# Moving the next pair's gather, the second activation transposes and the first pair's bias products behind the first down slice

### What does this kernel compute?

```python
def moe_ffn(h, router_w, router_b, w_gate_up, b_gate_up, w_down, b_down):
    logits = (t @ router_w + router_b).astype(jnp.float32)
    top_vals, top_idx = lax.top_k(logits, TOP_K)
    top_w = jax.nn.softmax(top_vals, axis=-1)
    combine = jnp.sum(jax.nn.one_hot(top_idx, N_EXPERTS, dtype=jnp.float32) * top_w[..., None], axis=1)
    ...
    for e in range(N_EXPERTS):
        gu = t @ w_gate_up[e] + b_gate_up[e]
        gate = jnp.minimum(gu[:, ::2], SWIGLU_LIMIT)
        up = jnp.clip(gu[:, 1::2], -SWIGLU_LIMIT, SWIGLU_LIMIT)
        act = (up + 1.0) * gate * jax.nn.sigmoid(gate * SWIGLU_ALPHA)
        y = act @ w_down[e] + b_down[e]
        out = out + combine[:, e:e + 1] * y.astype(jnp.float32)
```

### What does the change do?

In every pair, the transposes of the second half of the activations and the gather for the next pair now stand behind the first down slice; the transposes of the first half are alone between the last gate slice and the first down slice. In the first pair, both halves of the bias products stand behind the first down slice too, around the gather, and VectorE's additions of them move behind its SwiGLU. The first pair is taken out of VectorE's loop for it.

```diff
-            def job_dve(job, pair):
+            def job_dve(job, pair, first=False):
...
-                scatter_out(4 * job + TT, 1)
+                if not first:
+                    scatter_out(4 * job + TT, 1)
...
                 for n in range(GU_BANKS):
                     swiglu(n)
+                if first:
+                    scatter_out(0, 0)
                 for b in range(2):
                     dve.wait_ge(gather_mm, 2 * job + 2 + b + 1)
...
+                if first:
+                    scatter_out(TT, 1)
                 scatter_out(4 * job + 2 * TT, 0)
 
-            scatter_out(0, 0)
-            with dve.Fori(0, PAIRS) as i:
+            job_dve(0, 0, first=True)
+            with dve.Fori(1, PAIRS) as i:
                 job_dve(i, i)
...
                     pe.wait_ge(bdn_in, 16)
+                    pe.wait_ge(actT_ready, DN_SLICES)
...
-            def scatter_back(job, d):
+            def scatter_back(job, d, scattered=None):
...
                     pe.wait_ge(actT_ready, DN_SLICES * (job + 1))
+                    if scattered is not None:
+                        pe.wait_ge(scat_read, scattered)
...
                     pe.wait_ge(act_ready, 4 * job + 2 * s + 2)
-                    pe.wait_ge(scat_read, 4 * job + TT + s + 1)
+                    if not first:
+                        pe.wait_ge(scat_read, 4 * job + TT + s + 1)
...
                     last.then_inc(slice_done, 1)
-                    if first and s < N_OUT:
-                        down_bias(s)
-                    elif s == 0:
+                    if s == 0 and not first:
                         scatter_back(job, 1)
...
-                pe.wait_ge(oneh_ready, job + 2)
-                pe.wait_ge(gu_read, 4 * job + 2)
-                gather_half(0)
                 act_transposes(0)
-                gather_half(1)
-                act_transposes(1)
                 for s in range(DN_SLICES):
...
-                        last = down(s, d, (lambda: scatter_back(job, 0)) if ends and d == 1 else None)
+                        last = down(s, d, (lambda: scatter_back(job, 0, 2 * TT if first else None)) if ends and d == 1 else None)
...
                     if s < DN_SLICES - 1:
                         last.then_inc(slice_done, 1)
+                        act_transposes(1)
+                        pe.wait_ge(oneh_ready, job + 2)
+                        pe.wait_ge(gu_read, 4 * job + 2)
+                        if first:
+                            down_bias(0)
+                        gather_half(0)
+                        gather_half(1)
+                        if first:
+                            down_bias(1)
```

### Where does the old version spend its time?

The page is one execution under the profiler, slowest core; times in us unless marked ns, Lnnn a source line. Parts: engine busy times, 40 slices in busy tenths (PEclk is TensorE's granted clock), DMA queues, the critical chain, the costliest instruction groups (busy, mean ns, idle before and its releaser), DMA issues.

```text
span 1183.2 us, 13684 instructions
## 1 busy us (share of the span) xinstructions
PE 1089.6 (92%) x5153; PEld 523.4 (44%) x5153; DVE 333.2 (28%) x777; ACT 248.5 (21%) x479; POOL 73.5 (6%) x126
## 2 busy tenths in 40 slices
PE   6899998989999989898989898989898989898988
PEld 5778887554343424242434343424243434343433
DVE  4668766133121303030303030212121212121212
ACT  4686764101010101010101010101010101010101
POOL 4623501000000000000000000000000000000000
PEclk8999999989999999999999999999999999999999
DMA  9744533959999999999999999999999999999995
GB/s 328 244 137 160 178 129 131 412 207 389 426 427 427 429 428 427 429 429 428 429 428 428 429 429 427 430 428 429 429 427 429 429 428 429 429 428 429 428 428 213
DMA packets 48182, 442.21 MB, mean 374 GB/s; under 512 B 5340, under 2 KB 6536, under 8 KB 22968
## 3 DMA queue, kind: packets, MB, share of 16 engines
q1 hardware_dynamic: 46688, 437.37, 88.7%
q0 software_dynamic: 1392, 4.38, 1.3%
q10 hardware_dynamic: 72, 0.06, 0.0%
HBM read 440.69 MB, written 1.10 MB: 373 GB/s over the span
## 4 chain that ended last, share of the span: by engine, by line
PE 60%; DMA 33%; DVE 2%; issue 2%; ACT 2%; POOL 1%; SPq 1%; POOLq 0%; ACTq 0%
PE bank L1368 34%; PE bank L1149 22%; DMA ring<-in_expert_w_gate_up 17%; DMA slot<-in_expert_w_gate_up 15%; PE bank L1154 1%; PE bank L1397 1%; POOL ss L550 1%; POOL rs L551 1%; SPq L417 1%; ACT ring_r L602 0%; DMA g_rows<-in_attn_norm_g 0%; DMA bt<-bias_line 0%; ACT e L685 0%; PE bank L1405 0%; DVE e L904 0%
## 5 line engine op out<-in xcount | busy, mean ns | idle before, releaser
L1368 PE MATMUL bank<-ring,r_k 128*64 128x512 f32 x2304 | 522.5, 606 | 51.7 <-DMA ring<-in_expert_w_gate_up 48.6
L1368 PEld LDWEIGHTS bank<-ring,r_k 128*64 128x64 f32 x2304 | 174.6, 139 | 373.1 <-issue 371.2
L1368 PE MATMUL bank<-slot,r_k 128*64 128x512 f32 x768 | 171.8, 595 | 16.5 <-DMA slot<-in_expert_w_gate_up 12.9
L1097 DVE TENSOR_TENSOR xres<-xres,bank 128x512 f32<-128x512 f32 x68 | 46.8, 688 | 396.2 <-PE bank L1149 396.2
L1368 PEld LDWEIGHTS bank<-slot,r_k 128*64 128x64 f32 x768 | 60.3, 137 | 121.2 <-issue 121.2
L1103 DVE TENSOR_SCALAR slot<-bank 128x256 f32<-128x256 f32 x64 | 27.2, 425 | 298.4 <-PE bank L1368 298.4
L1149 PE MATMUL bank<-ring_r,xres_r 128*128 128x512 f32 (+1 forms) x416 | 103.8, 391 | 3.4 <-ACT ring_r L602 3.4
L784 ACT ACTIVATE pT<-bank 128x256 f32<-128x256 f32 x16 | 6.1, 384 | 416.3 <-PE bank L1426 416.3
L1149 PEld LDWEIGHTS bank<-ring_r,xres_r 128*128 128x128 f32 x416 | 75.2, 191 | 18.5 <-issue 4.5
L1149 PEld LDWEIGHTS bank<-pT,yb 128*128 128x128 f32 x544 | 68.4, 201 | 14.0 <-issue 13.0
L1149 PE MATMUL bank<-pT,yb 128*128 128x128 f32 x544 | 72.8, 289 | 1.0 <-DVE pT L1057 1.0
(11 more groups left out here) (167 smaller groups left out, 634.4 us busy)
## 6 DMA issues: line engine op xcount, KB each, us to landing
ring<-in_expert_w_gate_up SPq DMA_DIRECT2D x96, 2048.0 KB, 26.8
ring<-in_expert_w_down SPq DMA_DIRECT2D x46, 2048.0 KB, 26.9
slot<-in_expert_w_gate_up SPq DMA_DIRECT2D x30, 2048.0 KB, 26.9
slot<-in_expert_w_down SPq DMA_DIRECT2D x16, 2048.0 KB, 26.9
ring<-in_w_in SPq DMA_DIRECT2D x11, 2048.0 KB, 9.2
bt<-bias_line POOLq DMA_DIRECT2D x16, 256.0 KB, 3.8
ring<-in_w_out SPq DMA_DIRECT2D x2, 2048.0 KB, 8.5
slot<-in_expert_w_gate_up SPq DMA_DIRECT2D x4, 1024.0 KB, 15.6
```

The lines of the kernel that those rows point to most:

```text
L1097: nc.vector.tensor_tensor(xs, xs, Z[t][:, :], ALU.add).then_inc(scat_read, 1)
L1368: last = nc.tensor.matmul(ps[half, :], lhsT[:, k, half], chunk_row(c + a, r, c0), start=start, stop=stop)
```

### What were the times without the change?

| | |
|---|---|
| median of 3 runs | 1184.95 us (1184.82 to 1185.43) |
| profiled execution: its own time | 1185.08 us |
| its span | 1183.2 us |
| TensorE busy | 1089.6 us (92%) |
| DMA moved | 442.21 MB, mean 374 GB/s |
| granted clock, mean | 0.984 |
| TensorE waits for `ring` and `slot` chunks, from 340 us on | 48.6 + 12.9 us |

### What was expected?

The prediction took the kernel as bound by the weight stream, with time movable only at the stream's gaps and after the last landing: 1184.95 - 1.3 (stream) + 0.4 (tail) = 1184.1 us, range 1182.9 to 1185.8.

### Did it help?

The changed kernel takes 1189.63 us by median (1187.64 to 1190.93), against 1185.45 us of the kernel before on the same chips. The profiled execution took 1189.22 us, its span 1187.5 us (4.3 us above the span before).

A forecast was written before the change was run, and what follows sets the result against it.

The forecast's parts named there:

- -1.3 us for the stream: Weight stream: the first-pair gap falls from 2.6 to 0.7 us and a new gap of about 0.6 us opens; net -1.3 us.
- +0.4 us for the tail: After the last landing: TensorE stalls about 0.9 us before the first down slice, swallowing the 0.52 us wait; adds 0.4 us.
- the inside of the later pairs is worth nothing while the stream runs full: From the second pair on, rearranging TensorE's work inside a pair gains nothing; the queue moves about 428 GB/s without a gap.
- The idle time: From the second pair on: TensorE is idle some 4 us of the 58.7 us a pair takes.
- the old gap of 2.6 us at 272 us would shrink to 0.7: First pair: without 1.9 us of bias products ahead of the second gate slice, loads issue 1.9 us earlier; gap 0.7 us.
- would open a new gap of 0.6 us: First pair's end: stream runs dry near 311.6, loads need 1.8 us from issue to flow; new gap about 0.6 us.
- The sum let the first pair end 0.9 us later: First pair, bias products back before its second down slice: it ends at 310.4 us, against 309.5 before.
- the added stall would pull the clock down in the last pair: Last pair: down slices run partly at the lower clock after the last landing, about 1187.5 us; chance of slower 0.09.

### Why was the prediction wrong?

**What decided the time.** The change made the kernel 0.29% (3.4 us) slower for two reasons of like size. First, the tail (what follows the landing of the last weights), 2.0 to 2.1 us: in the last pair TensorE cannot start the first down slice before its chunks land, and the gather and second transposes (4.4 us), which used to fill that wait, now come after the slice, when the last chunks are already about to land. The last down slice starts 2.1 us behind the landing of its chunks, where it had waited 0.52 us for them before. With the new order in the later pairs alone the kernel took 1187.74 us, 1.0015 times the kernel before, with the slice 1.96 us late; with the gather of these pairs split, half of it ahead of the first down slice, the slice was 0.04 us late and the time 0.9996 of before. Second, the weight stream, 1.4 us: the second down slice of the first pair ends 3.6 us later, the loads it releases are issued late, and the stream has a gap of 3.5 us there, more than the 2.0 us that the closing of the old gap gives back. With the new order in the first pair alone the kernel took 1.0016 times the kernel before. With both eased (half of the gather ahead of the bias products in the first pair, half of it ahead of the first down slice in the later ones) it was 0.9994 (0.9982 to 1.0006). Of the prediction's sum, -1.3 us for the stream and +0.4 us for the tail, the runs made +1.4 and +2.1.

**That the inside of the later pairs is worth nothing while the stream runs full: right.** The stream's length, from the first pair to the last landing, was within 0.3 us of before in the kernel that had the new order in the later pairs only, though some of its pairs have a new wait of up to 1.0 us for the ScalarE copy and others new waits of up to 2.3 us for chunks. The idle time was put at some 4 us a pair; with the clock at full it is 6.1 us (58.70 - 52.58 in one pair of the kernel before), which alters nothing here.

**That the old gap of 2.6 us at 272 us would shrink to 0.7: right.** It measured 0.6 us. The loads are issued once the second gate slice ends, and without bias products in front of it that came 1.9 us sooner. In the kernel before, the queue stood empty for 1 us (window, busy us of PE, PEld, DVE, ACT, POOL, then clock, DMA share, GB/s):

```profile
272.00:273.00 1.00, 1.00 (x4) 0.47 (x3) 0.00 (x0) 0.00 (x0) 0.00 (x0) 1.00 0.00 0
```

The two loads that ended this were issued behind the slice, which ended at 272.29 us; in the next microsecond the rate was 229 GB/s. The Trainium skill ("DMA: Bandwidth & Descriptors", section "Anatomy of one DMA — SWDGE (gpsimd) path") says that DMA engines do not wait on semaphores and that the wait happens at the issuing sequencer. The traces agree: the rate falls to 0 GB/s at 272 us before, and after the change to 16 GB/s from 314 to 315 us, each time until the load that a late slice held back was issued.

**That the bias products, put back ahead of the second down slice, would open a new gap of 0.6 us: a step that failed by its size, 3.5 us.** The sum let the first pair end 0.9 us later; it ended 3.56 us later, and the 2.6 us between these two are nearly all of what the gap has too much. Two terms were missing. The change makes the bias products wait for the ScalarE copy of the second transposes (the added wait for `actT_ready` is in the diff), and TensorE idles 0.78 us for it a second time. And the gather behind them ran partly at half clock, 5.56 us instead of 3.93. Both figures are measured, but why the clock fell there stays open. With half the gather ahead of the bias products the first pair was 2.34 us shorter and the gap 1.1 us, near the forecast. So the net of the stream came out as +1.4 us, not -1.3 us. With the bias products nearly gone (8 columns instead of 512) the stream was 1.5 us ahead of before: that is what the move could give if the work had not come back in a worse place.

**That the tail would lose 0.4 us, from a stall of 0.9 us less the 0.52 us waited before: the step that failed in its reasoning, 2.1 us.** It let the first down slice start as soon as the ScalarE copy was done, 1.4 us behind the start of the transposes. But its own chunks were not there. The trace of before could tell this: the last gate slice was itself released by a landing, at 1148.21, the landings are 9.8 us apart (58.7 us for six), so the chunks of the first down slice landed near 1158, while TensorE in the new order would be ready for it 1.4 us behind the end of the last gate slice (1155.2 us), near 1156.7. The wait was invisible in the list of waits because the gather covered it, and a wait that is covered shows in no row. After the change it is there: 13.5 us in 6 waits for `in_expert_w_down`.

**That the added stall would pull the clock down in the last pair, so that its down slices run partly at the lower level: it did not happen there.** The down slices of the last pair took 7.09 and 5.37 + 1.94 us, at a granted clock of 1.00. A stretch of half clock fell ahead of them instead: in the profiled execution the last gate slice took 8.78 us instead of 7.09, behind a wait of 2.33 us for chunks that the kernel before has too. Its 1.7 us were taken from the wait that followed: the tail was 2.10 us, against 1.96 us in the profile of the new order in the later pairs alone, which has no such stretch there. Where half clock did follow an added stall, it was in the first pair (the gather above). The Trainium skill ("TensorE: Matmul & The Clock Gate", section "HAM oscillation — how this bites in real kernels") describes that a wait for DMA between groups of matmuls makes the next group start at the lower clock; the traces agree for some waits of 2.3 to 2.7 us and not for others.

The chance given to slower by over 0.2% was 0.09. The errors in the stream and in the tail lie in the same direction, and the interval did not allow for either.

What stays open: where the half clock of the first pair's gather comes from. Both profiles in which the gather follows a 0.78 us wait and full bias products have it (the changed kernel, and the new order in the first pair alone); the one with the same wait and 8-column products has not, nor the two with half the gather in between. That is too few to name a cause. Open too is why, with half the gather ahead of the bias products, the last landing came 1 us later than the gaps of its stream account for. The profiles also differ by up to 2.1 us in when the first pair begins (255.3 to 257.4 us), over orders old and new alike; the figures above leave that out.

### What carries over to other kernels?

Before work is moved in a kernel bound by a load stream, write the landing time of every chunk on the timeline, also of those that nobody waits for: in a stream without gaps they came 9.8 us apart here, so one that is waited for fixes the others. Work that stands in front of a slice whose data has not landed is free, and the same work behind that slice is paid for wherever the stream ends. And where a product takes over a buffer from another engine's copy, count that copy as a stall (0.7 to 0.9 us here) unless independent work of TensorE stands between.

### What did the runs show of the hardware?

From 340 us on, the stretches of half clock in the kernel before stand behind waits, but not behind each of them: seven gate slices took 8.5 to 8.8 us instead of 7.09, at 433.59, at 609.85, 668.58 and 727.31, and again at 903.50, 962.22 and 1020.96 us, each behind a wait of 2.7 us. Six others, at 492.36, 551.12, 786.04, 844.77, 1079.69 and 1138.42 us, had the same wait and full clock. One of each kind, and the windows (us, PE, PEld, DVE, ACT, POOL, clock, DMA share, GB/s) over the first and over the whole pair of the second:

```profile
609.85 8.78 PE L1368 MATMUL bank<-ring,r_k 128*64 128x512 f32 x32 [2.70 <-DMA ring<-in_expert_w_gate_up]
...
1079.69 7.09 PE L1368 MATMUL bank<-ring,r_k 128*64 128x512 f32 x32 [2.70 <-DMA ring<-in_expert_w_gate_up]
```

```profile
609.80:619.00 9.20, 9.15 (x34) 3.37 (x34) 0.00 (x0) 0.00 (x0) 0.00 (x0) 0.81 1.00 427
...
1060.30:1119.00 58.70, 52.58 (x247) 21.44 (x246) 11.25 (x25) 6.87 (x12) 0.00 (x0) 1.00 1.01 428
```

The granted clock is 0.81 over the first and 1.00 over the whole later pair, with the same wait of 2.70 us in both. The engine ran at 1.2 instead of 2.4 GHz for part of the first. Inside the stream this costs nothing: behind the slice at 609.85 us TensorE still waits 0.63 us for the chunks of the next one.
